# Grouped attention in pairs of heads: transposes and value products two steps behind the scores instead of one

## The chip, the cores and the metric

One core of one Trainium2 chip runs the whole program. The metric is the device time in microseconds (us), as the median of several runs; lower is better. Engines are called as in the profile: PE is the matmul engine (PEld its weight loads), DVE the vector engine, ACT the scalar engine, POOL GpSimd, SP the engine that issues the weight DMAs.

## What is computed

The program is a chain of two models over 512 tokens of width 1024. The first has two layers with feed-forward blocks, latent attention, a convolution and a long-filter mixer. The second has one layer whose attention part is the subject here:

```
for i in 4 query blocks of 128 tokens, for 16 heads in 4 groups:
  s_c = q_b . k_c * scale      -> masked softmax over 31 compressed keys
  s_s = q_b . k_s * scale      -> softmax over the selected blocks (here all blocks up to the query)
  s_w = q_b . k_w * scale      -> softmax over the window (here all keys up to the query)
  out = g0 * p_c v_c + g1 * p_s v_s + g2 * p_w v_w
y = gm0 * y_nsa + gm1 * y_rnn + gm2 * y_x ;  h = h + y @ w_o
```

Beside it stand the projections u @ w for the merge gates gm0 and gm2 and for the queries q, which need only u.

## The kernel before

The attention is `pairs`, written once for each engine: `pairs` on PE (L817 to L944), on ACT (L1595 to L1662) and on DVE (L2417 to L2502). The order of every engine is written out by hand and held together by counting semaphores; there is no planner. The loop runs over 32 steps. A step is one query block i = 0 to 3 of one pair of heads; eight pairs follow each other, so i runs 0, 1, 2, 3, eight times. The keys of block i are n = 128 (i + 1) long. In a step each of two heads ("units") has two parts, the selected and the windowed attention.

What the engines do in step s:

- PE: scores of step s into four PSUM banks (L856), after waiting that ACT has done the exponentials of step s - 1 and that the rotated queries are ready (`rope_done`, L853). In a step with i = 0 also the compressed scores (L848), before the others. Then the probabilities of step s - 1 are turned by transposes through one PSUM bank, `pair_turned`, four 128x128 blocks at a time ("a group": i + 1 groups in a step, L905). ACT copies each group to `pt2` (L1638) before the next one may be written. Behind the last group come the value products of step s - 1 (L936), in an i = 0 step behind the product with the compressed values (L928).
- In the gaps before, between and behind the groups, `project` (L861) puts chunks of the projections that run beside the attention. A chunk is three matmuls of 128x512 (L872, L874, L876) and one eighth of a block of weights. `CHUNKS` says how many chunks a step has: 4, 8, 8, 4 for i = 0, 1, 2, 3. `beside_at` derives from it in which step a block ends; a block of q then needs a rotation product (L916) and one of gm2 the product of the cross attention (L920), both put behind a middle group. They are called extras.
- DVE: adds the mask and takes the maxima of the scores of both units (L2451 to L2453), in an i = 0 step behind the four operations on the compressed scores (L2437 to L2443); takes the output of a finished pair (L2459, merged by L2887 and L2888); does the DVE part of the extras (L2467 to L2470 for q, which ends with `rope_done`; L2476 and L2477 for gm2); and last waits for the exponentials of this same step and scales the probabilities of both units (L2494 to L2499, semaphore `p_norm`).
- ACT: takes the ended projections (L1367), copies the turned groups, first half of them, then the exponentials of unit 0 (L1653, L1655), then the other half, then those of unit 1. An exponential waits for the maxima (`s_max`).
- POOL splits each block of weights into a high and a low part (L566, L571) when the product two blocks earlier is done (`gemm_done`).

The probabilities of a unit lie in one of four pairs of SBUF buffers (`prob2`), taken in turn. Behind the attention, ACT and DVE split y2 into `u_hi` (L2025) and `u_lo` (L2894) for the product with w_o; ACT leaves `pairs` only when its loop has passed all of its waits, among them the one for `pv_done` of the last value products (L1629 in its last turn).

## Time and profile before

| | |
|---|---|
| median of 3 runs | 3103.79 us (3103.06 to 3112.31) |
| span of the profiled execution | 3100.9 us |
| PE busy | 3033.2 us, 98% |
| PE weight loads busy | 2367.9 us, 76% |
| DVE busy | 1604.1 us, 52% |
| ACT busy | 726.0 us, 23% |
| POOL busy | 1908.6 us, 62% |
| granted clock of PE | 0.997 |
| attention in pairs | about 2373.5 to 2680.3 us |

The profiled execution's span lies 2.9 us under the median of the runs; the rest is around the span. Busy time of PE is modelled at the ends of the matmuls, so successive matmuls overlap in the rows: the start times tell more than the durations. Rows of a timeline give the start in us, the duration in us, the engine, the line, the operation and, in brackets, the idle time before it with what ended it.

### The profile page before, as it was taken

Reading aid. Unit: us, or ns where it says so; the run is one execution under the profiler, and the core shown is the slowest. Engines: PE = TensorE matmul, PEld = TensorE weight load, DVE = VectorE, ACT = ScalarE, POOL = GpSimd, SP = SyncE. Lnnn points to the kernel's source line nnn. Section 1 sums busy time; section 2 is a strip of 40 time slices with the busy share of each in tenths; the row PEclk is TensorE's granted clock in tenths of the full one; section 3 lists DMA queues with packets and bytes.
Section 4 is the critical chain, followed back from the end, with each engine's and each line's share of the span. In section 5 each row is a group of like instructions: output and inputs, shape, how many; then the busy total and the mean of one; then the engine's idle time right before and its main releaser. Section 6 shows DMA issues by size and latency. Waiting matters only on the chain.

```text
span 3100.9 us, 39044 instructions
## 1 busy us (share of the span) xinstructions
PE 3033.2 (98%) x14310; PEld 2367.9 (76%) x14310; DVE 1604.1 (52%) x2302; ACT 726.0 (23%) x1414; POOL 1908.6 (62%) x2079
## 2 busy tenths in 40 slices
PE   8999999999999999999999999999999999999998
PEld 6887866678888888786757888877777666778786
DVE  5424488853123432447885322256863888561524
ACT  3101022731001110111173100134332444320101
POOL 7867764057777776776414777766744333486875
PEclk9999999999999999999999999999999999999999
DMA  4322322012323232231301232323222111132322
GB/s 148 112 78 96 108 82 79 8 55 102 102 88 113 89 105 85 93 118 61 99 14 43 98 111 82 106 98 118 92 95 68 42 42 42 48 100 86 107 81 75
DMA packets 79691, 261.23 MB, mean 84 GB/s; under 512 B 16078, under 2 KB 19342, under 8 KB 78896
## 3 DMA queue, kind: packets, MB, share of 16 engines
q1 hardware_dynamic: 61488, 238.86, 23.3%
q10 hardware_dynamic: 18048, 20.27, 2.2%
q8 instruction: 101, 1.65, 0.2%
q14 instruction: 54, 0.44, 0.0%
HBM read 257.00 MB, written 2.10 MB: 84 GB/s over the span
## 4 chain that ended last, share of the span: by engine, by line
PE 43%; DVE 5%; ACT 1%; issue 1%; POOL 1%; DVEq 0%; ACTq 0%; POOLq 0%
PE psum L612 11%; PE psum L614 10%; PE psum L613 10%; PE psum L856 1%; PE psum L872 1%; PE psum L936 1%; PE psum L876 1%; PE psum L874 1%; DVE mx L2452 1%; DVE prob L2499 1%; PE psum L905 1%; PE psum L779 1%; DVE u_lo L2128 1%; PE psum L1286 0%; PE psum L1194 0%
## 5 line engine op out<-in xcount | busy, mean ns | idle before, releaser
L571 POOL TENSOR_TENSOR w_lo<-w_raw,w_hi 128x256 fp32r<-128x256 f32 (+2 forms) x1644 | 1417.4, 892 | 34.3
L566 POOL TENSOR_SCALAR w_hi<-w_raw 128x1024 fp32r<-128x1024 f32 (+2 forms) x411 | 472.7, 1150 | 1070.7 <-PE psum L614 665.8
L612 PE MATMUL psum<-u_hi,w_hi 128*128 128x512 f32 x2336 | 926.3, 397 | 25.6 <-DVE u_lo L2128 13.2
L614 PE MATMUL psum<-u_hi,w_lo 128*128 128x512 f32 x2336 | 910.4, 390 | 0.0
L613 PE MATMUL psum<-u_lo,w_hi 128*128 128x512 f32 x2336 | 909.8, 389 | 0.0
L612 PEld LDWEIGHTS psum<-u_hi,w_hi 128*128 128x128 f32 x2336 | 438.8, 188 | 149.3 <-issue 35.1
L614 PEld LDWEIGHTS psum<-u_hi,w_lo 128*128 128x128 f32 x2336 | 438.7, 188 | 92.5
L613 PEld LDWEIGHTS psum<-u_lo,w_hi 128*128 128x128 f32 x2336 | 439.1, 188 | 91.5 <-issue 3.3
L612 PE MATMUL psum<-h_hi,w_hi 128*128 128x512 f32 x960 | 374.7, 390 | 3.5 <-issue 3.5
L614 PE MATMUL psum<-h_hi,w_lo 128*128 128x512 f32 x960 | 373.7, 389 | 0.0
L613 PE MATMUL psum<-h_lo,w_hi 128*128 128x512 f32 x960 | 373.5, 389 | 0.0
L2251 DVE TENSOR_TENSOR htmp<-psum,rinv 128x512 f32<-128x512 f32 x88 | 60.8, 691 | 370.2 <-PE psum L614 370.2
L612 PEld LDWEIGHTS psum<-h_hi,w_hi 128*128 128x128 f32 x960 | 180.2, 188 | 46.7 <-issue 9.5
L1486 ACT ACTIVATE h_hi<-htmp 128x512 fp32r<-128x512 f32 (+1 forms) x120 | 75.9, 632 | 568.9 <-DVE htmp L2256 481.9
L614 PEld LDWEIGHTS psum<-h_hi,w_lo 128*128 128x128 f32 x960 | 180.2, 188 | 37.6
L613 PEld LDWEIGHTS psum<-h_lo,w_hi 128*128 128x128 f32 x960 | 180.2, 188 | 37.2
L2231 DVE SCALAR_TENSOR_TENSOR x<-psum,x 128x512 f32<-128x512 f32 x48 | 33.2, 692 | 329.8 <-PE psum L614 329.6
L2270 DVE TENSOR_TENSOR h_lo<-htmp,h_hi 128x512 fp32r<-128x512 f32 (+1 forms) x120 | 116.4, 970 | 107.1 <-ACT h_hi L1486 107.1
L1474 ACT ACTIVATE sg<-full 128x512 f32<-128x512 f32 x88 | 55.7, 632 | 438.0 <-DVE full L2248 437.8
L2248 DVE TENSOR_TENSOR full<-psum,rinv 128x512 f32<-128x512 f32 x88 | 60.8, 691 | 138.1 <-PE psum L614 137.8
L2110 DVE SCALAR_TENSOR_TENSOR x<-psum,x 128x512 f32<-128x512 f32 x56 | 38.7, 690 | 168.7 <-PE psum L614 158.0
L2531 DVE SCALAR_TENSOR_TENSOR tails<-conv_pad,cols,tails 128x512 f32<-128x512 f32 x120 | 118.4, 1011 | 1.8
(366 smaller groups left out, 3409.7 us busy)
## 6 DMA issues: line engine op xcount, KB each, us to landing
w_raw<-in_w SPq DMA_DIRECT2D x335, 512.0 KB, 3.3
w_raw<-in_w SPq DMA_DIRECT2D x48, 768.0 KB, 4.3
w_raw<-in_w SPq DMA_DIRECT2D x32, 640.0 KB, 3.9
w_c<-in_w_c ACTq DMA_DIRECT2D x2, 2048.0 KB, 8.4
x<-in_xt SPq DMA_DIRECT2D x2, 1024.0 KB, 7.8
decay<-in_decay ACTq DMA_DIRECT2D x16, 128.0 KB, 3.8
dft<-in_dft ACTq DMA_DIRECT2D x8, 256.0 KB, 4.5
idft<-in_idft ACTq DMA_DIRECT2D x4, 512.0 KB, 5.6
```

The costliest lines, as they stand in the source:

```text
L566: pool.tensor_scalar(hi, raw, 1.0, 1.0, ALU.mult, ALU.mult).then_inc(w_hi_ready, 1)
L571: ins = pool.tensor_tensor(lo[:, part], raw[:, part], hi[:, part].bitcast(F32), ALU.subtract)
L612: pe.matmul(out, hi[:, c, :], rhs_hi(c), start=(s == 0), stop=False)
L613: pe.matmul(out, hi[:, c, :], rhs_lo(c), start=False, stop=False)
L614: mm = pe.matmul(out, lo[:, c, :], rhs_hi(c), start=False, stop=(s == k - 1))
L1474: act.activation(sg[c % 2][:, :], full[c % 2][:, :], ACT.Silu).then_inc(gate_ready, 1)
L1486: act.activation(dst, htmp[c % 2][:, :], ACT.Copy).then_inc(h_hi_ready, 1)
L2110: dve.scalar_tensor_tensor(x[:, c, :], ring[m % 4][:, :], scale, x[:, c, :], ALU.mult, ALU.add).then_inc(taken[m % 4], 1)
L2248: dve.tensor_tensor(full[c % 2][:, :], ring[gate % 4][:, :], rinv[:, :], ALU.mult).then_inc(taken[gate % 4], 1)
L2251: dve.tensor_tensor(hid, ring[up % 4][:, :], rinv[:, :], ALU.mult).then_inc(taken[up % 4], 1)
L2270: dve.tensor_tensor(dst, htmp[c % 2][:, :], high.bitcast(F32), ALU.subtract).then_inc(h_ready, 1)
L2531: ins = dve.scalar_tensor_tensor(acc, src, c("conv_w", TAPS * t + tap), acc, ALU.mult, ALU.add)
```

## The change

- `BEHIND = 2`: on PE, ACT and DVE what used to handle step s - 1 (transposes, copies, value products) now handles step s - 2. The loops run to `steps + BEHIND` (one more on DVE).
- `prob2` gets a fifth and a sixth pair of buffers, in memory that is free in this stage (one of them is `sq[1]`, `htmp[1]`). The q blocks therefore all use `htmp[0]`.
- DVE scales the probabilities of step s - 1 directly behind the maxima of step s. Before, it scaled those of step s at the end of step s.
- `CHUNKS` becomes 8, 8, 6, 6 for the first pair, 6, 6, 8, 4 for the next six and 4, 4, 4, 0 for the last.

```
-CHUNKS = [c for p in range(8) for c in ((4, 8, 8, 4) if p < 7 else (4, 8, 4, 0))]
+CHUNKS = [c for p in range(8) for c in ((8, 8, 6, 6) if p == 0 else (6, 6, 8, 4) if p < 7 else (4, 4, 4, 0))]
+BEHIND = 2
...
+        prob2.append([mid(f"prob24{b}", [P, T], H_AT + (40 + 2 * b) * K1) for b in range(2)])
+        prob2.append([sq[1], htmp[1]])
...  # PE
-                for s in range(steps + 2):
+                for s in range(steps + BEHIND):
-                    last = [(units[2 * s - 2 + e], u0 + 2 * s - 2 + e) for e in range(2)] if 1 <= s <= steps else []
+                    old = 2 * (s - BEHIND)
+                    last = [(units[old + e], u0 + old + e) for e in range(2)] if old >= 0 else []
...
-                        if s == steps and g:
+                        if s >= steps and g:
                             hold(score_c, 3)
...
-                            pe.wait_ge(p_norm, p0 + parts_of(units, 2 * s - 2) + part + 1)
+                            pe.wait_ge(p_norm, p0 + parts_of(units, old) + part + 1)
...
-                                    mm = pe.matmul(out[:, :], rot[:, :], htmp[t % 2][:, :], start=True, stop=True)
+                                    mm = pe.matmul(out[:, :], rot[:, :], htmp[0][:, :], start=True, stop=True)
...  # ACT
-                            act.wait_ge(rope_done, w.rope - 1)
-                            take(htmp[t % 2][:, :], src[:, :], m)
+                            act.wait_ge(rope_done, w.rope)
+                            take(htmp[0][:, :], src[:, :], m)
...
-                    if s >= 2:
-                        act.wait_ge(pv_done, u0 + 2 * s - 2)
-                    groups = units[2 * s - 2]["i"] + 1 if 1 <= s <= steps else 0
+                    old = 2 * (s - BEHIND)
+                    if old > 0:
+                        act.wait_ge(pv_done, u0 + old)
+                    groups = units[old]["i"] + 1 if old >= 0 else 0
...  # DVE
-                for s in range(steps + 2):
-                    if s == steps + 1:
+                for s in range(steps + BEHIND + 1):
+                    if s == steps + BEHIND:
                         before_last()
...
+                    for e in range(2 if 1 <= s <= steps else 0):
+                        u, k = units[2 * s - 2 + e], u0 + 2 * s - 2 + e
+                        ...  the same sum, reciprocal and two scalings as below, of the step before
-                    if s >= 2 and units[2 * s - 3]["closes"]:
-                        dve.wait_ge(pv_done, u0 + 2 * s - 2)
+                    valued = 2 * (s - BEHIND)
+                    if valued > 0 and units[valued - 1]["closes"]:
+                        dve.wait_ge(pv_done, u0 + valued)
...
-                    for e in range(2 if s < steps else 0):
-                        u, k = units[2 * s + e], u0 + 2 * s + e
-                        ...
```

## Rows read from the trace of the kernel before

**Rows 1.** Stretch view of one pair; columns: us, busy of each engine (instructions), clock, DMA.
```profile
2488.50:2526.74 38.24, 37.77 (x246) 26.53 (x245) 31.59 (x73) 17.27 (x56) 12.15 (x15) 1.00 0.14 43
```
**Rows 2.** Waits, 2373 to 2682 us: who waited for whom, us in total, times, longest.
```profile
PEld psum L905 <- ACT pt L1638: 14.6, 26, 1.0
PE psum L905 <- ACT pt L1638: 3.4, 8, 0.7
```
**Rows 3.** Timeline of PE, 2490 to 2519 us.
```profile
2490.00 0.40 PE L876 MATMUL psum<-u_hi,w_lo 128*128 128x512 f32 x1
2490.78 0.66 PE L905 MATMUL psum<-ident,prob 128*128 128x128 f32 x4 [0.38 <-ACT pt L1638]
...
2491.50 0.39 PE L874 MATMUL psum<-u_lo,w_hi 128*128 128x512 f32 x1
...
2495.08 0.50 PE L872 MATMUL psum<-u_hi,w_hi 128*128 128x512 f32 x1
...
2503.34 1.56 PE L856 MATMUL psum<-k,q 64*128 64x384 f32 x8
...
2516.11 0.40 PE L876 MATMUL psum<-u_hi,w_lo 128*128 128x512 f32 x1
2516.55 0.66 PE L905 MATMUL psum<-ident,prob 128*128 128x128 f32 x4
...
2518.14 0.39 PE L874 MATMUL psum<-u_lo,w_hi 128*128 128x512 f32 x1
```
**Rows 4.** Chain that ended last, in order of time: start, us, what.
```profile
2490.24 0.50 ACT pt L1638
```
**Rows 5.** Timeline of DVE, 2497 to 2525 us.
```profile
2497.71 0.69 DVE L2887 SCALAR_TENSOR_TENSOR psum<-gm,psum 128x512 f32<-128x512 f32 x1
...
2501.36 0.63 DVE L2494 SCALAR_TENSOR_TENSOR sums<-e,cols,sums 128x1 f32<-128x1 f32 x1 [2.24 <-ACT prob L1655]
...
2503.06 0.21 DVE L2494 SCALAR_TENSOR_TENSOR sums<-e,cols,sums 128x1 f32<-128x1 f32 x1
...
2503.50 0.73 DVE L2499 TENSOR_SCALAR prob<-prob,ri,gates 128x256 f32<-128x256 f32 x2
2504.93 0.43 DVE L2451 TENSOR_TENSOR psum<-psum,causal 128x256 f32<-128x256 f32 x1 [0.69 <-PE psum L856]
...
2507.92 0.16 DVE L2453 SCALAR_TENSOR_TENSOR nb<-mx,floors 128x2 f32<-128x2 f32 x1
...
2518.11 0.68 DVE L2467 TENSOR_TENSOR sq<-htmp,cosq 128x512 f32<-128x512 f32 x1
...
2519.44 0.69 DVE L2470 TENSOR_TENSOR q<-psum,sq 128x512 f32<-128x512 f32 x1
...
2523.91 1.18 DVE L2499 TENSOR_SCALAR prob<-prob,ri,gates 128x512 f32<-128x512 f32 x2
2525.01 0.42 DVE L2437 TENSOR_TENSOR psum<-psum,cmask 128x256 f32<-128x256 f32 x1
```
**Rows 6.** Timeline of POOL, one split of a block of weights.
```profile
2499.86 2.81 POOL L571 TENSOR_TENSOR w_lo<-w_raw,w_hi 128x256 fp32r<-128x256 f32 x4
```
**Rows 7.** Timeline of PE at the start of the stage.
```profile
2379.33 1.14 PE L856 MATMUL psum<-k,q 64*128 64x256 f32 x8 [0.72 <-ACT prob L1655]
```
**Rows 8.** Timeline of PE, last step with scores and the two behind it.
```profile
2664.87 0.66 PE L905 MATMUL psum<-ident,prob 128*128 128x128 f32 x4
...
2669.77 1.53 PE L936 MATMUL psum<-pt,v 128*64 128x128 f32 x24 [0.69 <-ACT pt L1638]
2671.36 0.63 PE L905 MATMUL psum<-ident,prob 128*128 128x128 f32 x4
...
2676.76 1.97 PE L936 MATMUL psum<-pt,v 128*64 128x128 f32 x32 [0.69 <-ACT pt L1638]
...
2686.61 0.50 PE L612 MATMUL psum<-u_hi,w_hi 128*128 128x512 f32 x1 [1.27 <-DVE u_lo L2894]
```
**Rows 9.** Timeline of ACT, behind its last copy of the stage.
```profile
2678.80 3.76 ACT L2025 ACTIVATE u_hi<-y 128x512 fp32r<-128x512 f32 x7 [2.09 <-PE psum L936]
```

More of the change, by code:

```diff
@@ L1599, in pairs @@
                 turns = turns_before = 0
-                for s in range(steps + 2):
+                for s in range(steps + BEHIND):
                     ended, extras, starts = beside_at(s)
@@ L1647, in pairs @@
                             j, n_ = k % 8, u["n"]
-                            keep, sc = u["keep"][k % 4], score[e]
+                            keep, sc = u["keep"][k % len(prob2)], score[e]
                             act.wait_ge(s_max, k + 1)
-                            if s >= 2:
+                            if s > BEHIND:
                                 act.wait_ge(g_turned, turns_before)
@@ L2423, in pairs @@
                 prob_rows = prob_c[:, :].rearrange("p (t n) -> p t n", n=CPAD)
-                for s in range(steps + 2):
-                    if s == steps + 1:
+                for s in range(steps + BEHIND + 1):
+                    if s == steps + BEHIND:
                         before_last()
@@ L2455, in pairs @@
                            .then_inc(s_max, 1)
-                    if s >= 2 and units[2 * s - 3]["closes"]:
-                        dve.wait_ge(pv_done, u0 + 2 * s - 2)
+                    for e in range(2 if 1 <= s <= steps else 0):
+                        u, k = units[2 * s - 2 + e], u0 + 2 * s - 2 + e
+                        j, n = k % 8, u["n"]
+                        dve.wait_ge(exp_done, p0 + parts_of(units, 2 * s - 2 + e + 1))
+                        link(dve.scalar_tensor_tensor(sums[:, j, 1:2], e0[:, j, 0:1], col("npad", None, u["i"]),
+                                                      sums[:, j, 1:2], ALU.mult, ALU.add))
+                        link(dve.reciprocal(ri[:, j, 0:2], sums[:, j, 0:2]))
+                        for b in range(2):
+                            keep = u["keep"][k % len(prob2)][b][:, 0:n]
+                            dve.tensor_scalar(keep, keep, ri[:, j, b:b + 1], u["gate"][:, b:b + 1], ALU.mult,
+                                              ALU.mult).then_inc(p_norm, 1)
+                    valued = 2 * (s - BEHIND)
+                    if valued > 0 and units[valued - 1]["closes"]:
+                        dve.wait_ge(pv_done, u0 + valued)
                         take_tile(w.item - i0, pair_out[:, :]).then_inc(o_taken, 1)
@@ L2466, in pairs @@
                         if kind == "q":
-                            step(dve.tensor_tensor(sq[0][:, :], htmp[t % 2][:, :], cosq[:, :], ALU.mult))
+                            step(dve.tensor_tensor(sq[0][:, :], htmp[0][:, :], cosq[:, :], ALU.mult))
                             dve.wait_ge(aux_done, a + 1)
```

13 lines of the change are left out of this document (2 added, 11 removed).

## The prediction, made before the changed kernel ran

> **What bounds the kernel now.** I read the busy shares first: PE is busy 98% of the span at full clock, so only time in which PE waits can be won, plus its ends. The stretch view of one pair of heads [rows 1] says the same of this stage: a pair takes 38.24 us, PE is busy 37.77 of them, DVE 31.59, ACT 17.27. DVE is loaded to 83% but is no bound by its sum. Then the waits [rows 2]: in the whole stage of some 307 us PE and its weight loads wait for the copy L1638 before transposes 14.6 us in 26 waits; no row names a scaling (L2499) as what released PE. So the wait that a second step of distance takes away by name does not show. What can be won is indirect.
>
> To see what the waits are worth I use start times [rows 3]. A projection matmul is followed by the next thing 0.23 us later when nothing is missing (spacing of the rows between 2490.78 and 2491.50 and of their like). Two kinds of wait stand in a full pair:
> - Ping-pong through the one bank: transposes, one chunk, transposes. From 2516.11 it goes on at 2516.55, 0.44 us, so 0.21 is lost. This happens wherever one chunk alone stands between two groups and no extra; before, twice in a pair (once in the i = 3 step, once in the i = 0 step; the latter's like of the row stands 8 us later).
> - A late copy: from 2490.00 to 2490.78, so 0.55 is lost. The chain runs through that copy at 2490.24 [rows 4]. ACT had come late to it because the exponentials of unit 0 stand before it, these waited for the maxima, and the maxima stood behind the scalings of the i = 3 step on DVE: the last of those runs from 2523.91 for 1.18, and only at 2525.01 does the compressed part begin, some two us after the scores were there [rows 5]. Once in a pair.
> Sum 0.97 us for each of seven pairs. Waits before value products lose under 0.1 each, and I leave them out on both sides. At the start the second step's scores wait 0.72 for exponentials [rows 7]. At the end the last matmul of the first w_o tile comes 1.27 late, seen from PE, at 2686.61 [rows 8].
>
> **The work is the same.** PE, ACT and DVE execute the same instructions in both kernels but for a few fillers (L623) in the drain, which run while PE waits for a copy. No DMA is added; SP and POOL keep their order. So the time changes by the waits alone. I go through them in order.
>
> **Start.** Step 0 gets eight chunks instead of four, 2.8 us more work (4 x 3 x 0.23) in front of the scores that waited 0.72. The wait goes: -0.7.
>
> **A full pair.** PE now turns i = 2, 3, 0, 1 in the steps with the scores of i = 0, 1, 2, 3. With 6, 6, 8, 4 chunks the gaps hold 1, 2, 1, 2 in the i = 0 step, 1, 1, 1, 1, 2 in the i = 1 step, 2, 3, 3 in the i = 2 step and 1, 1, 2 in the i = 3 step. The extras move: a q block ends for the i = 2 step and a gm2 block for the i = 3 step, so the two steps with most groups have none.
> - Ping-pong: once in the i = 0 step and three times in the i = 1 step; in the i = 3 step the gm2 product fills the gap. 4 x 0.21 = 0.84 instead of 0.42.
> - The late copy of 0.55 goes, since the maxima of the i = 0 step start with their scores. What is late next is the third copy in the i = 1 step. The exponentials of unit 0 stand before it on ACT and begin when the second copy ends; the copy starts some 0.4 us after its group is turned. That costs about 0.24 beyond the ping-pong, an estimate from the 1.0 us that a unit's exponentials of 256 columns take.
> - **The rotation of q.** Scores of the i = 3 step wait for `rope_done` (L853). Before, the q extra stood in the i = 3 step on a DVE that had nothing else before it than the maxima. Now DVE does, in the i = 2 step, in this order: maxima, both scalings of the step before, the output of the finished pair, then the rotation, and PE's next scores stand behind it. From the rows [rows 5]: 0.1 from the first chunk to the masks; masks and maxima of 384 columns 2504.93 to 2508.08, 3.15; two scalings of 256 columns at 1.17 each (2503.06 to 2504.23), 2.35; the output, two operations of 0.69 with a gap, 1.41; the rotation 2518.11 to 2520.13, 2.02. Sum 9.03. PE's own work in that step, first chunk to next scores [rows 3]: 2495.08 to 2503.34, 8.26, plus the rotation product, which stretches transposes-to-second-matmul from 0.72 (2490.78 to 2491.50) to 1.59 (2516.55 to 2518.14), 0.86. Sum 9.12. The margin is 0.1 us, less than a semaphore's way. I take 0.15 lost.
> Sum 0.84 + 0.24 + 0.15 = 1.23 instead of 0.97: +0.26, times 7 is +1.8.
>
> DVE gains something that PE does not see: scalings beside a split of POOL take longer. In [rows 5] the first unit takes 1.70 (2501.36 to 2503.06) while POOL works until 2502.67 [rows 6], the second 1.17 behind it. With the new places the splits fall beside the scalings of i = 3 only, so DVE's busy time in a pair should go from 31.6 to about 29.5.
>
> **Drain.** Before, from the last scores to the end of the value products it is 2664.87 to 2678.7 (1.95 behind 2676.76), 13.8 us [rows 8]: 6.5 for the step's own three groups and 7.3 for the four groups of i = 3, at 1.35 a group. Now three rounds stand there. The first (two groups, with the gm2 product) cannot end before the copy that stands behind the exponentials of unit 0: the value products start 4.9 after the scores as at 2669.77, and take 1.0, together 5.9. The second, three groups at 1.35 and 1.5, is 5.5. The third is 7.3. Sum 18.7, which is 4.9 more. Of that, 1.9 is work that was done in an earlier step before (two groups of 0.44 and 1.0 of products); so 3.0 more is lost. The chunks that left the last pair are work of the first now and count nothing.
>
> **Behind the stage.** ACT no longer passes a wait for the last value products before `u_hi`: its last turn waits for those of the step before. In [rows 9] it sat 2.09 us for that. DVE's low parts and the last tile follow it, so the last `u_lo` comes 2.0 earlier against the products and the 1.43 lost before 2686.61 (2684.95 + 0.23 to 2686.61; 1.27 in the idle column) goes. -1.4. The fillers before the w_o product cover the rest, so its start does not move.
>
> **Sum.** -0.7 + 1.8 + 3.0 - 1.4 = +2.7 us. On the profiled execution: 3100.9 + 2.7 = 3103.6; the median stands 2.9 above it: 3106.5 us.
>
> The Trainium skill, "Perfetto Trace Analysis", Optimization Strategy, says that the same gap repeating on the engine that should be full can mean too little SBUF or PSUM for the next tile. The trace agrees with it, and it speaks against this change: the gap that repeats, 0.21 us, is at the one PSUM bank, and the change adds SBUF buffers.
>
> **The rivals.**
> - *The gaps close.* With DVE early, ACT makes its copies on time and the third copy and the rotation cost nothing; the ping-pong is partly hidden. Then a pair loses 0.42 instead of 0.97: -3.9 for seven, sum -3.9 - 0.7 + 3.0 - 1.4 = -3.0, 3100.8 us. For it: DVE's relief. Against it: the gaps of one chunk are in the new plan as before. Chance 0.2.
> - *The rotation becomes the bound.* If DVE's sequence in the i = 2 step is longer than 9.12 by 1.0 to 1.5 us, PE waits that long in each of seven pairs: 7 to 10.5 in place of the 1.05 that the forecast holds for it. That is 3112.5 to 3116, middle 3114 us. It decides from the point at which one more scaling of that step falls beside a split (0.5 each by rows 5) or the two operands of L2467 are held up. For it: the margin of 0.1. Against it: the split before it ends at about the first masks, and the next starts near the end of the eighth chunk, when the rotation has nearly begun. The Trainium skill, "SBUF — State Buffer", Who interferes with whom, says that a DVE instruction with two SBUF inputs is shut out for the whole of a POOL instruction that reads SBUF. No row here shows L2467 beside POOL; by that rule the middle of this rival would be the time if the split began before it. Chance 0.14.
> - *A saving of most waits at once.* All waits of the pairs go (-6.8), the start and the end as above and the drain costs 3.0: -5.9, 3097.9 us. Chance 0.06. To get under 3094.5 the drain would have to cost nothing as well.
> - *The change is not what it says* (the distance is there but nothing moves): it would be 3103.8 with the drain's +3.0 and the end's -1.4, inside the forecast's range.
>
> **How the numbers follow.** The forecast, waits exchanged for waits, has 0.6: 3106.5, own range 3102 to 3110. The range for 8 in 10 reaches over the second case and into the third: 3099 to 3114. A difference of 0.3% is 9.3 us, about what a measurement of this kernel can tell from none. All that PE loses in this stage, start and end together, is some 15 us, so faster by more than that has 0.05; slower by more needs the rotation case at its middle or above, 0.13; same 0.82.
>
> **What would show it.** In the trace after: no wait at the second step's scores; transposes with one chunk between them still 0.44 behind the last chunk; PE's scores in the i = 3 steps with or without a wait for DVE L2470 (the rotation case); DVE busy per pair near 29.5; the drain 18 to 19 us; no wait before the last matmuls of the first w_o tile. If a full pair takes under 37.9 us the second case is right; over 39.2, the third. The prediction fails if PE's work itself changes its pace, which the sum excludes.

## The result, and the profile after

| | before | after |
|---|---|---|
| median | 3103.64 us (3102.44 to 3112.31, 9 runs) | 3117.99 us (3109.68 to 3121.04, 9 runs) |
| ratio to before | | 1.0035, 95% interval 1.0024 to 1.0046 |
| span of the profiled execution | 3100.9 us | 3116.7 us |
| granted clock of PE, whole span | 0.997 | 0.994 |

The change makes the kernel slower by 0.35%, and the median of 3117.99 us lies outside the forecast range of 3099 to 3114 us. The page of the kernel after, its first lines (engine, busy time, share of the span, instructions):

```profile
span 3116.7 us, 39066 instructions
PE 3045.6 (98%) x14322; PEld 2378.8 (76%) x14322; DVE 1583.2 (51%) x2302; ACT 725.3 (23%) x1414; POOL 1905.8 (61%) x2079
```

PE is busy for 12.4 us more with twelve matmul records more, all of them fillers of the drain. Most of the busy time that came is not work but pace. So the first comparison is by start times and not by busy shares. I read where the first scores of every pair and the w_o product start, in both traces:

| us | before | after | difference |
|---|---|---|---|
| first scores of the stage start at | 2372.40 | 2382.01 | +9.6 |
| first pair | 34.23 | 31.63 | -2.6 |
| second pair | 38.24 | 42.32 | +4.1 |
| third to seventh pair, each | 38.24 | 38.07 | -0.2 |
| last pair to first w_o matmul | 44.23 | 52.32 | +8.1 |
| w_o matmul to the end of the span | 420.6 | 418.1 | -2.6 |

The sum is +15.8, which is the difference of the spans. Three places hold it: something ahead of the stage, the seam of the first two pairs, and the last pair. The first, second and last pair must be read together, since chunks, a product for gm2 and a step's transposes and products moved between them: +9.6 for the three, by chance the same figure as the +9.6 ahead of the stage.

**Ahead of the stage.** Stretch view of the kernel after, then of the kernel before, at the products that make the memory's keys and values, some 140 us ahead of the attention (columns as in [rows 1]; the granted clock is the third number from the end):

```profile
2234.00:2238.00 4.00, 2.75 (x25) 2.57 (x23) 3.96 (x4) 0.38 (x1) 3.92 (x4) 1.00 0.44 135
2238.00:2242.00 4.00, 4.00 (x22) 4.00 (x22) 4.00 (x5) 0.00 (x0) 3.99 (x4) 0.52 0.31 117
```
```profile
2234.00:2238.00 4.00, 2.75 (x24) 2.57 (x24) 3.96 (x5) 0.38 (x1) 3.92 (x5) 1.00 0.43 133
2238.00:2242.00 4.00, 3.74 (x34) 3.59 (x33) 4.00 (x5) 0.23 (x1) 4.00 (x4) 1.00 0.19 76
```

Up to 2238 the two agree, PE's idle time too; the kernel after is 0.43 us behind there. PE had waited twice just before (timeline of PE, kernel after):

```profile
2232.26 0.35 PE L615 MATMUL psum<-mem_hi,w_hi 128*128 128x256 f32 x1 [1.38 <-POOL w_lo L574]
...
2236.62 0.30 PE L1226 MATMUL psum<-w_hi,mem_hi 128*128 128x128 f32 x1 [1.25 <-POOL w_lo L574]
```

Then the clock after falls to half, 1.2 GHz, and stays there for 20.5 us, while it stays at 2.4 GHz before. Nothing of the change touches this part. Behind it the kernel after is 9.5 us late, so the stretch cost 9.1 of the 9.6 us at the head of the table, and whether the change has a hand in it is a question for the experiments.

**A full pair.** The same view of one pair of the kernel after, the counterpart of [rows 1]:

```profile
2493.70:2531.77 38.07, 37.89 (x248) 26.45 (x246) 29.03 (x73) 17.05 (x56) 11.90 (x15) 1.00 0.13 43
```

38.07 us where 38.24 stood, and DVE 29.03 where 31.59 stood. The steady part won 0.17 us a pair; the forecast had it lose 0.26.

**The waits that are new.** From the waits of the stage (who waited for whom, us in total, times, longest):

```profile
PEld psum L909 <- ACT pt L1643: 15.5, 33, 1.5
```

This is the copy of [rows 2], with seven waits more: a full pair has four where it had three, and the drain five where it had four. The two large waits are seen in PE's timeline. Kernel after, the second pair and then the last pair, in its i = 2 step:

```profile
2423.84 0.50 PE L876 MATMUL psum<-u_hi,w_hi 128*128 128x512 f32 x1 [2.44 <-DVE y L2494]
...
2665.48 0.50 PE L876 MATMUL psum<-u_hi,w_hi 128*128 128x512 f32 x1
...
2669.28 0.40 PE L880 MATMUL psum<-u_hi,w_lo 128*128 128x512 f32 x1
2673.22 2.07 PE L932 MATMUL psum<-pt_c,v_cmp 64*128 64x512 f32 x2 [3.55 <-DVE y L2894]
2675.22 1.12 PE L940 MATMUL psum<-pt,v 128*64 128x128 f32 x8
2676.27 3.06 PE L860 MATMUL psum<-k,q 64*128 64x512 f32 x8
```

L932 is the product with the compressed values. It opens the bank of the new pair's output and waits for `o_taken`: DVE must have taken the output of the pair before. DVE in the same step:

```profile
2665.58 0.43 DVE L2456 TENSOR_TENSOR psum<-psum,causal 128x256 f32<-128x256 f32 x1 [3.33 <-PE psum L860]
...
2669.10 0.74 DVE L2470 TENSOR_SCALAR prob<-prob,ri,gates 128x256 f32<-128x256 f32 x2
2669.75 0.21 DVE L2465 SCALAR_TENSOR_TENSOR sums<-e,cols,sums 128x1 f32<-128x1 f32 x1
2670.00 0.17 DVE L2467 RECIPROCAL ri<-sums 128x2 f32<-128x2 f32 x1
2670.20 1.64 DVE L2470 TENSOR_SCALAR prob<-prob,ri,gates 128x256 f32<-128x256 f32 x2
2671.76 0.68 DVE L2893 SCALAR_TENSOR_TENSOR psum<-gm,psum 128x512 f32<-128x512 f32 x1
2672.48 0.69 DVE L2894 SCALAR_TENSOR_TENSOR y<-psum,y 128x512 f32<-128x512 f32 x1
```

The output (L2893, L2894) stands behind masks, maxima and both scalings and ends 7.6 us after the first mask. In a full pair PE reaches L932 7.5 us after its first chunk, with eight chunks and the rotation product before it. In the last pair there are four chunks and no rotation: PE is there after 4.2 us and waits 3.55. What follows runs at half clock, as the durations say (3.06 us for the scores L860 at 2676.27, 1.99 for the same shape elsewhere) and the stretch view of the kernel after:

```profile
2672.00:2679.00 7.00, 5.78 (x18) 2.40 (x18) 1.13 (x2) 0.00 (x0) 1.78 (x3) 0.54 0.26 77
```

In the second pair the waiting instruction is the first matmul of a new block (L876 at 2423.84). Its bank still holds the product for gm2, and DVE frees it only behind the four operations on the compressed scores, the maxima and the scalings of the longest step, i = 3. With 8, 8, 6, 6 chunks the block for gm2 is finished in the i = 3 step, so its product (L924, 2418.39) falls into the i = 0 step behind it, the one step in which DVE has all of this in front.

### The profile page after: what moved, and what is told of

The parts are those of the page before. It is cut to its first block, busy times and chain, and to the rows that moved or that the text cites. A ratio compares the mean times of both kernels' runs of the same rounds, so it can differ in the third digit from the quotient of the medians.

```text
span 3116.7 us, 39066 instructions
## 1 busy us (share of the span) xinstructions
PE 3045.6 (98%) x14322; PEld 2378.8 (76%) x14322; DVE 1583.2 (51%) x2302; ACT 725.3 (23%) x1414; POOL 1905.8 (61%) x2079
## 4 chain that ended last, share of the span: by engine, by line
PE 46%; DVE 3%; ACT 1%; issue 1%; POOL 0%; DVEq 0%; ACTq 0%; POOLq 0%
PE psum L615 11%; PE psum L617 10%; PE psum L616 10%; PE psum L876 1%; PE psum L860 1%; PE psum L940 1%; PE psum L880 1%; PE psum L878 1%; PE psum L909 1%; PE psum L1226 1%; PE psum L782 1%; DVE u_lo L2133 1%; PE psum L1290 0%; PE psum L1198 0%; PE psum L924 0%
```

## Experiments

The runs were made in four groups, each beside the kernel before on the same chip; its medians there were 3103.12, 3103.07, 3103.15 and 3109.72 us (29, 35, 35 and 28 runs). The first group holds the runs up to "old chunks"; the second the scalings in the old place, the two banks and the fillers ahead; the third the last pair, all repairs and the early exit; the fourth the fillers at the start of the stage. "Changed kernel" is the kernel after. Ratios are to the kernel before. The times of several kernels fall into two groups some 8 to 10 us apart, which the runs with fillers below explain. The start-time table of the experiments (us; first, second, one of the third to seventh pair, last pair to first w_o matmul):

| kernel | first | second | steady | last | stage |
|---|---|---|---|---|---|
| before | 34.23 | 38.24 | 38.24 | 44.23 | 307.9 |
| after | 31.63 | 42.32 | 38.07 | 52.32 | 316.6 |
| output first | 33.18 | 42.32 | 38.08 | 47.17 | 313.1 |
| first pair 8, 8, 8, 4 | 33.22 | 38.08 | 38.11 | 51.45 | 313.3 |
| both | 34.78 | 38.11 | 38.10 | 47.16 | 310.5 |
| old chunks | 36.61 | 47.05 | 46.4 to 50.4 | 56.5 | 387.2 |
| scalings in the old place | 31.51 | 40.36 | 38.10 | 47.05 | 309.5 |
| last pair 2, 2, 8, 0 | 31.62 | 42.35 | 38.10 | 47.26 | 311.7 |
| both and two banks | 34.71 | 38.10 | 38.10 | 43.62 | 306.9 |

### Output ahead of the scalings

The theory: the last pair waits because the output stands behind the scalings on DVE. The rival: the drain alone is that much longer.

```
# DVE, in pairs: moved up, between the maxima of step s and the scalings of step s - 1
+                    valued = 2 * (s - BEHIND)
+                    if valued > 0 and units[valued - 1]["closes"]:
+                        dve.wait_ge(pv_done, u0 + valued)
+                        take_tile(w.item - i0, pair_out[:, :]).then_inc(o_taken, 1)
+                        w.item += 1
                     for e in range(2 if 1 <= s <= steps else 0):
```

> The changed kernel, but DVE takes the output of a finished pair before the two scalings of the step before, instead of behind them. Theory A (the loss sits at the last pair: with four chunks instead of eight in its i = 2 step PE reaches the compressed value product before DVE has taken the output, waits 3.5 us, and runs the next 6.8 us at half clock): the wait falls to about 0.6 us, the half clock there goes, and the span drops by 5 to 6.5 us against the changed kernel's run of the same kind; no other stretch moves by more than 0.5 us. Theory B (the loss is the longer drain and the busier bank of the transposes, the wait is a detail): at most 3 us, and the half clock stays away only by chance.

Measured: 3108.04 us (3105.13 to 3117.8, 12 runs), ratio 1.0014 [1.0002, 1.0025]. The last pair took 47.17 us instead of 52.32. Timeline of PE in this kernel:

```profile
2662.32 1.12 PE L932 MATMUL psum<-pt_c,v_cmp 64*128 64x512 f32 x2 [0.43 <-DVE y L2894]
...
2663.96 1.99 PE L860 MATMUL psum<-k,q 64*128 64x512 f32 x8
```

The wait is 0.43 instead of 3.55, and L860 is at full clock (1.99). So the wait cost 5.15 us, the half clock behind it included. The wait in the second pair stayed, with 2.45 us, and so did the 42.32.

### First pair with 8, 8, 8, 4 chunks

```
-((8, 8, 6, 6) if p == 0 else ...
+((8, 8, 8, 4) if p == 0 else ...
```

> The changed kernel with 8, 8, 8, 4 chunks for the first pair instead of 8, 8, 6, 6. The first gm2 block then ends one step earlier and its product no longer stands in an i = 0 step in which DVE first has maxima and the longest scalings to do. Theory A (a seam between two chunk patterns costs 2.4 us): PE's wait for DVE's y in the second pair goes, and the first two pairs together take 2.0 to 2.5 us less. Theory B (DVE is simply late there): the wait reappears at another instruction within the pair, and the two pairs together keep their 74 us within 0.5.

Measured: 3109.21 us (3105.44 to 3117.79, 11 runs), ratio 1.0012 [1.0, 1.0025]. The second pair took 38.08 us, and no wait for L2494 is left in it; the first pair took 1.6 more, since the product for gm2 (L924) now stands in it, at 2409.69 in this trace, and not in the second, at 2418.39 in the changed kernel. So for the two pairs together it is 71.30 us against 73.95: the seam cost 2.65 us, the wait of 2.44 and little else. The last pair was slow as in the changed kernel, 51.45, with the same wait of 3.54. This profiled execution, one of the slow ones (3114.89 us), has the 20.5 us at half clock from 2238 us too. The two waits are independent of each other.

### Both

> Both edits: output taken before the scalings, and 8, 8, 8, 4 chunks for the first pair. Theory A: the two repairs add up, 7 to 9 us under the changed kernel; without a half-clock stretch ahead of the attention the span comes to 3099 to 3101 us, level with the kernel before or 1 us under it, the drain's 3 us being what keeps it from more. Theory B (both waits only hide a loss spread over the pairs): it stays 3 us or more above the kernel before.

Measured: 3104.32 us (3101.46 to 3111.5, 12 runs), ratio 1.0002 [0.9991, 1.0013]. Stretch view of one pair of this kernel:

```profile
2485.00:2523.10 38.10, 37.92 (x248) 26.44 (x248) 29.03 (x72) 17.04 (x55) 11.91 (x15) 1.00 0.13 43
```

With the two waits gone the kernel is level with the one before, as far as this can be told. The stage took 310.5 us against 307.9, and 1.7 of those 2.6 us came back behind it (from the first w_o matmul to the start of the last norm's product 404.69 us, before 406.43).

### Distance of two with the old chunks

This tells whether the new distribution of chunks is a part of the change or a by-product.

```
-CHUNKS = ... ((8, 8, 6, 6) if p == 0 else (6, 6, 8, 4) if p < 7 else (4, 4, 4, 0))]
+CHUNKS = ... ((4, 8, 8, 4) if p < 7 else (4, 8, 4, 0))]
```

> The changed kernel with the chunk numbers of the kernel before (4, 8, 8, 4 and 4, 8, 4, 0). Theory A (the new numbers are needed, since step i = 1 now turns the four groups of i = 3 and i = 0 the three of i = 2): the q extra falls into the i = 3 step and the gm2 extra into i = 0 with the bank freed late by DVE, so PE waits some 2 us for DVE's y in every pair: 38.1 becomes 39 to 41 us a pair, the span 8 to 18 us more than the changed kernel. Theory B (numbers matter only through the copy ping-pong): within 0.5 us a pair of 38.07.

Measured: 3183.31 us (3178.74 to 3189.08, 5 runs), ratio 1.0252 [1.0236, 1.0269]: 80 us more than before, 65 more than the changed kernel. That is far beyond the 8 to 18 us that I had expected, and the wait that I had expected, for the gm2 bank, is not the one that came. Waits of the stage, and 50 us of it in the stretch view:

```profile
PE psum L852 <- DVEq L2489: 31.1, 7, 4.7
PE psum L932 <- DVE y L2894: 18.7, 7, 3.5
```
```profile
2500.00:2550.00 50.00, 42.80 (x243) 29.57 (x242) 31.74 (x71) 16.26 (x54) 12.42 (x15) 0.86 0.10 32
```

DVEq is DVE's queue, and the wait at L852 is the one for `rope_done`. So this is the mechanism of the rival "the rotation becomes the bound", in another place: the q block ends where its rotation stands, in the i = 3 step, behind the scalings of the i = 2 step on DVE. These run beside a split of POOL here, and so does the first operation of the rotation, the one with two operands in SBUF (L2484, in the prediction L2467): it took 1.20 to 1.21 us in all seven, and 0.68 to 0.69 in every other profiled run. The wait for the output is there in every pair too. PE has eight chunks in that step but no rotation product, and DVE needs longer: its scalings of 256 columns take 2.06 and 1.31 us where 0.74 is seen undisturbed. 49.8 us of waits in seven pairs would be 7.1 a pair; the pairs took 8 to 12 us more than 38.1. Most of the rest is half clock: 0.86 is granted in these 50 us, and behind the waits there are twelve stretches of 3.4 to 6.8 us at half clock. So the new distribution is a part of the change, without which the distance of two costs 80 us.

### Scalings in the old place

The changed kernel with distance two and its chunks, but each step's scalings at the end of that step on DVE, as before the change.

```
 # DVE, at the end of the loop body
-                    for e in range(2 if 1 <= s <= steps else 0):   # behind the maxima, of step s - 1
+                    for e in range(2 if s < steps else 0):         # last in the step, of step s
```

> The changed kernel with DVE's scalings back at the end of their own step, as in the kernel before; distance, buffers and chunks as changed. Theory A (the 0.17 us a pair that the change wins come from the maxima no longer standing behind the scalings of the long i = 3 step): a pair takes 38.3 to 39 us instead of 38.07, with the late copy back in the steps of the scores of i = 0; the output and the q rotation come earlier in DVE's order, so the 3.5 us wait of the last pair falls to under 1.5. Theory B (what is won comes from the distance): a pair stays at 38.1 and the whole run gets 2 to 4 us shorter by the last pair alone.

Measured: 3104.79 us (3101.5 to 3115.74, 12 runs), ratio 0.9998 [0.9985, 1.001]. A steady pair took 38.10, the same as with the scalings moved. The last pair took 47.05 and L932 waited 0.5 us in it; the seam's matmul (L876) waited 0.46, and the first two pairs took 71.87 us together, 0.6 above those with 8, 8, 8, 4. So the second part of the change, the scalings behind the next maxima, wins nothing that I can see (if it won something, a pair was to take 38.3 to 39 us without it), and it is what put the output and gm2 behind the scalings. Without it both new waits shrink to 0.5 us each, with no other repair.

### More chunks just ahead of the output wait in the last pair

A second proof of the same wait from PE's side: the last pair's twelve chunks as 2, 2, 8, 0, nothing changed on DVE.

```
-else (4, 4, 4, 0))]
+else (2, 2, 8, 0))]
```

> The changed kernel with 2, 2, 8, 0 chunks for the last pair instead of 4, 4, 4, 0, all else as changed. Theory A (the wait for the output stands where PE has too few chunks before it): the wait of 3.5 us and the half clock behind it go; but the four groups of the i = 1 step stand with two chunks among them and the three of the i = 0 step too, 4 to 5 more ping-pongs bare of cover at 0.7 to 0.9 each: net 1 to 4 us under the changed kernel. Theory B (DVE is late by itself): the wait stays above 2 us.

Measured: 3110.27 us (3105.5 to 3114.77, 12 runs), ratio 1.0018 [1.0007, 1.0029]. The last pair took 47.26 us, and no wait at L932 is left. With PE arriving later or DVE earlier the result is the same 47.2; the wait is settled from both sides.

### Two banks for the transposes of the drain

What remains of the cost is the drain. In both kernels its groups go at 1.35 us each, one transposing and copying after the other through one bank. Kernel "both", with every second group of the drain going to a bank of scores that is no longer used, and without the fillers between the groups:

```
+                        dst, free = pair_turned, turns
+                        if s >= steps:
+                            if turns % 2 == 0:
+                                dst = drain_turned           # banks[5]
+                                pe.wait_ge(exp_done, p0 + parts_of(units, 2 * steps))
+                            free = turns - 1 if s > steps or g else turns
+                        pe.wait_ge(g_taken, free)
```

> The kernel with output first and 8, 8, 8, 4 chunks for the first pair, and in the two steps behind the last scores the groups turned alternately through the transposes' bank and a score bank that is free by then; the fillers there are left out. Theory A (the drain's loss is the one bank: 1.35 us a group where PE needs 0.45): seven groups at some 0.7 to 0.8 each, the drain 3 to 4 us shorter, the run 3097 to 3099 us where the kernel before takes 3103. Theory B (ACT's copies bound the drain, not the bank): under 1.5 us gained.

Measured: 3107.06 us (3098.53 to 3111.12, 12 runs), ratio 0.9999 [0.9987, 1.0012]; the runs lie in two groups, five at 3098.5 to 3100.4 and seven at 3107 to 3111.1. Timeline of PE in this kernel, from the end of the scores to the last products:

```profile
2664.14 0.66 PE L914 MATMUL psum<-ident,prob 128*128 128x128 f32 x4
...
2677.16 1.97 PE L945 MATMUL psum<-pt,v 128*64 128x128 f32 x32 [0.70 <-ACT pt L1649]
```

15.0 us from the first transposes to the end of the last products; in "both" the same stretch is

```profile
2663.45 0.66 PE L909 MATMUL psum<-ident,prob 128*128 128x128 f32 x4
...
2680.01 1.97 PE L940 MATMUL psum<-pt,v 128*64 128x128 f32 x32 [0.69 <-ACT pt L1643]
```

18.5 us. The second bank is worth 3.5 us here, and the last pair is 43.62, below the 44.23 of before. What hides it in the median is the two groups of times.

### Fillers ahead of the memory's products

The kernel before and the changed kernel, each with fillers (small matmuls whose result nothing reads, L623 before, L626 after) where PE waits for splits of weights, 1.4 and 1.25 us each, just ahead of 2238 us. A third wait, 0.44 us in the kernel before, gets two. They are 14 in all, 28 records in the trace. Nothing else changes.

```
+                out = open_bank(m)
+                hold(out, 6 * k)
-                multiply(n, open_bank(m)[:, 0:MEM], KC, ...
+                multiply(n, out[:, 0:MEM], KC, ...
...
                 out = open_bank(m)
+                hold(out, 2 if k else 6)
                 pe.wait_ge(w_split, n + 1)
```

> The kernel before, with 14 small filler products in front of PE's three waits for split weights in the memory key and value products, 130 us ahead of the attention. Of 29 runs of the kernel before, 10 lay 8 us above the others; a run of the changed kernel shows 20.5 us at half clock there from 2238 us. Theory A (the 8 us are that stretch of half clock, which starts or not after these short waits and has nothing to do with the change): nearly all runs fall within 3101 to 3105 us, and the 8 us group is gone or halved. Theory B (the 8 us have another cause): the share of runs at 3110 to 3112 stays near a third.

> The changed kernel with the same fillers far ahead of the attention. Theory A: the runs come together at 3107 to 3114 us, without the group at 3117 to 3121, so its median falls from 3118 to about 3110 while the lowest time stays; what is left above the kernel before is 5 to 7 us, the change's own. Theory B (the median's 14 us are the change's): the median stays at 3115 or more.

Measured: the kernel before with them 3101.73 us (3100.95 to 3103.31, 12 runs), ratio 0.9988 [0.9978, 0.9997]; the changed kernel with them 3111.14 (3108.43 to 3112.73, 12 runs), ratio 1.0017 [1.0007, 1.0026]. Stretch view of the former at the place of the half clock:

```profile
2234.00:2238.00 4.00, 4.00 (x37) 3.93 (x36) 4.00 (x4) 0.38 (x1) 3.92 (x4) 1.00 0.42 131
2238.00:2242.00 4.00, 4.00 (x36) 3.89 (x36) 4.00 (x4) 0.38 (x1) 4.00 (x5) 1.00 0.10 36
```

Of the kernel before alone, 10 of 29, 14 of 35, 10 of 35 and 16 of 28 runs lay above 3108 us, 50 of 127; with the fillers none of 12 did. The times have nothing between 3104.02 and 3109.52, and the mean granted clock parts them the same way: 0.994 or 0.995 in all 50, 0.997 or 0.998 in the other 77. No upper execution of the kernel before was profiled; the three kernels without these fillers whose profiled execution has such a mean clock (the changed one, the one with 8, 8, 8, 4 chunks and the one with the scalings in the old place) all have the 20.5 us at half clock there, and no other has. So the upper group of times is this stretch at half clock, the change did not bring it into the program, and the fillers take it out of both. Between the two kernels with fillers the difference is 9.4 us, where I had expected 5 to 7, and this is the price of the change as it stands. Of the 14.3 us between the medians some 5, an estimate from these two differences, belong to the chance of that stretch. In the profiled execution of the changed kernel with fillers the first matmul behind the wait for gm2 starts at half clock:

```profile
2417.47 0.79 PE L876 MATMUL psum<-u_hi,w_hi 128*128 128x512 f32 x1 [2.45 <-DVE y L2497]
...
2417.20:2420.60 3.40, 3.13 (x10) 2.10 (x12) 1.84 (x6) 0.00 (x0) 1.52 (x3) 0.50 0.25 63
```

and its second pair took 43.72 instead of 42.32, 1.4 more.

### All repairs together, with either place of the scalings

First both repairs, two banks and the fillers; then the same with the scalings in the old place.

> All repairs of the changed kernel together: output before the scalings, 8, 8, 8, 4 chunks first, two banks in the drain, and the fillers 130 us ahead of the attention. If the parts add up: the fillers take the group at 3107 to 3111 us away, the median comes to 3097 to 3099 us, 3 to 4 us under the kernel before with the same fillers (3101.7), with an interval clear of 1. If two steps of distance are worth nothing at all and only the drain repair and the earlier u_hi count, the same number comes out, so the pair time must tell: 38.1 against 38.25.

> The same with DVE's scalings back at the end of their own step. The theory that the scalings behind the next maxima bring nothing at distance two: within 1 us of the run before it in this list, a pair at 38.1. The rival (they help where DVE is full): 1 to 3 us slower.

Measured: 3100.89 us (3097.93 to 3102.11, 12 runs), ratio 0.9985 [0.9976, 0.9994]; and 3101.77 us (3097.11 to 3103.85, 12 runs), ratio 0.9989 [0.998, 0.9998]. The steady pairs are the same 38.09 in both. This is the second time that the place of the scalings makes no difference that can be told. I had expected 3097 to 3099 us. Single runs were that fast, the two profiled ones among them (3097.93 and 3097.11), and neither of these has half clock in the stage; others took up to 3103.85. That led to the fillers at the start of the stage below.

### The kernel before with the early exit of ACT

The change has one gain that needs no second step of distance: ACT leaves `pairs` without the wait for the last value products, so `u_hi` starts earlier. Kernel before with fillers and this alone:

```
-                    if s >= 2:
+                    if 2 <= s <= steps:
                         act.wait_ge(pv_done, u0 + 2 * s - 2)
```

> The kernel before with the fillers, and ACT no longer waits for the last value products when it leaves the attention, which the changed kernel does by its loop's new end. Theory: the 1.27 us idle before the last matmuls of the first w_o tile goes, the run 1.2 to 1.6 us under the kernel before with fillers alone (3101.7): 3100.1 to 3100.5, maybe one more where the last norm product falls into full clock. Rival: the next w_o tile's residual sum on DVE is late instead and under 0.5 us comes out.

Measured: 3100.87 us (3100.28 to 3101.97, 12 runs), ratio 0.9986 [0.9977, 0.9995], 0.9 below the same kernel without it (3101.73), which ran in another group. In the traces the stretch from the first w_o matmul to the last norm's product is 405.03 us against 406.41, 1.4 less, which is the price in the forecast. And it stands beside the kernel with all repairs, measured in the same group at 3100.89: at this point the distance of two with every repair wins nothing over the distance of one with the exit alone.

### Fillers at the start of the stage

Every kernel so far may start the stage at half clock, 3.4 or 6.8 us of it, behind two waits of 0.77 and 0.72 us for ACT's gates. Three kernels get fillers there: the one with all repairs, the kernel before with early exit, and the changed kernel, each with its fillers of above.

```
+            hold(out, 5)          # ahead of the gates' transposes
             wait_taken(pe, src)
...
                 steps = len(units) // 2
+                hold(score_c, 4)  # at the head of pairs
```

> All repairs and the fillers 130 us ahead, plus nine small fillers in PE's two waits for ACT just before the attention. Suspect (half clock at the start of the attention makes the groups): no half-clock stretch at 2370 us, the runs together within 1.5 us at 3097 to 3098.5. Rival (the groups have another cause, such as the drain without fillers): the groups at 3098 and 3101.5 stay.

> The kernel before with the fillers ahead, ACT's early exit and the same nine fillers. Suspect: little to win, since PE waits for exponentials in the second step anyway, which takes up what half clock cost: 0 to 1 us under 3100.9. If so the repaired kernel beats it by 2 to 3 us. Rival: it gains as much as the repaired kernel, and two steps of distance bring nothing.

> The changed kernel with the fillers ahead and the same nine fillers. Suspect: its median falls from 3111.1 to 3108 or 3109, so that its own loss against the kernel before with fillers (3101.7) is 6 to 7 us, as the one trace said; the rest of its spread comes from the half clock behind the 3.5 us wait of the last pair. Rival: it stays at 3111.

Measured, in this order: 3097.15 us (3096.52 to 3098.39, 11 runs), ratio 0.9971 [0.9961, 0.9981]; 3100.06 (3098.99 to 3100.61, 12 runs), 0.9981 [0.9971, 0.9991]; 3109.9 (3107.56 to 3111.25, 12 runs), 1.001 [1.0, 1.002]. These ratios are to a kernel before whose median in this group of runs was 3109.72, since more than half of its runs met the half clock; between the three themselves the comparison is clean. The changed kernel is 9.8 us slower than the repaired kernel before; I had expected 6 to 7, from one trace. The distance of two with all repairs is 2.9 us faster than the repaired kernel before and is the best version here, with a highest run of 3098.39, below every run of the two kernels compared. How much of this belongs to the distance is not shown: the second bank in the drain was given to this kernel alone, and the kernel before, whose drain has seven groups at the same 1.35 us, was not run with one. What the bank does not touch, the second to seventh pair, is 1.0 us shorter in the traces (228.5 against 229.5).

## Why the prediction was wrong, step by step

**Start, -0.7.** The wait before the second step's scores is gone as said, but the time is not. Its share has to be worked out. A stretch of 3.4 us at half clock at the start costs 1.55 us in the kernels with the distance of two (first pair 33.18 against 31.63, and 34.78 against 33.22) and 0.64 in the one before (34.23 against 33.59 in the kernel before with all fillers), where a wait for exponentials stood behind it and took up the rest: it is 1.68 us at full clock and 0.72 [rows 7] behind the half clock. Without half clock the stage would be 309.0 us in "both" (310.5 less 1.55) and 307.3 before, 1.7 more. Six steady pairs give 0.9 of gain and the drain 2.8 of loss (below), which leaves about -0.2 for the start; and with half clock at the start, as in "both" and in the profiled run before, it is +0.7. The wait that I took for idle time had hidden a slow start.

**A full pair, +0.26.** Measured -0.17. The ping-pong was right: with one chunk between, the groups come 0.17, 0.21, 0.15 and 0.30 us late in a pair of the kernel after, 0.83 in sum where the forecast has 0.84. The two terms that I added for the new order, 0.24 for a third copy and 0.15 for the rotation, make up the difference: without them the step would have said 0.84 - 0.97 = -0.13. The rotation was the closest call, 9.03 against 9.12 us. The trace after, DVE and then PE in an i = 2 step:

```profile
2438.41 0.43 DVE L2456 TENSOR_TENSOR psum<-psum,causal 128x256 f32<-128x256 f32 x1 [5.80 <-PE psum L860]
...
2441.48 0.21 DVE L2465 SCALAR_TENSOR_TENSOR sums<-e,cols,sums 128x1 f32<-128x1 f32 x1
...
2442.58 0.21 DVE L2465 SCALAR_TENSOR_TENSOR sums<-e,cols,sums 128x1 f32<-128x1 f32 x1
...
2443.68 0.69 DVE L2893 SCALAR_TENSOR_TENSOR psum<-gm,psum 128x512 f32<-128x512 f32 x1
...
2446.33 0.69 DVE L2487 TENSOR_TENSOR q<-psum,sq 128x512 f32<-128x512 f32 x1
```
```profile
2438.31 0.50 PE L876 MATMUL psum<-u_hi,w_hi 128*128 128x512 f32 x1
...
2447.44 1.99 PE L860 MATMUL psum<-k,q 64*128 64x512 f32 x8
```

PE's side is 9.13, as computed. DVE's is 8.71, from the first chunk to 2447.02, and not 9.03. The operations took what was forecast. But the sum added durations, and each of the four later parts starts 0.08 or 0.09 us before the row ahead of it ends: a unit's scalings with their sum and reciprocal come every 1.10 us, where I had taken 1.17 from start to end. So the margin is 0.4 us, not 0.1, and no split of POOL lies beside the scalings in this step to take it away. The rotation rival did not come true in the changed kernel. DVE's busy time went to 29.03, forecast 29.5.

**The second pair, not in the sum.** The forecast took the first pair for eight chunks more in step 0 and nothing else. It never asked in which step each block of 8, 8, 6, 6 ends. The product for gm2 falls into the i = 0 step there and nowhere else, it is freed behind DVE's longest queue, and PE waits 2.44 us. Cost: 2.65 us, and 1.4 more where the clock falls behind it.

**Drain, +3.0 (18.7 us).** Right: 18.5 us measured in "both", and 18.1 in the changed kernel itself. It is 4.7 above the 13.8 of before, of which 1.9 is moved work: +2.8, forecast +3.0.

**The last pair's wait, not in the sum.** This is the step that failed most, and the number for it stood in the prediction. DVE's order in the i = 2 step was written down, and up to the end of the output it sums to 0.1 + 3.15 + 2.35 + 1.41 = 7.0 us. I held it against PE's way in a full pair only, and there only against the next scores. In the last pair PE's way to L932 is four chunks and two groups of transposes, 4.2 us. That is a wait of 2.8 us by the prediction's own terms, and it was 3.55: the second unit's scalings took 1.64 us instead of 0.74, beside POOL's work on a block of weights, which began at 2669.84, and the overlaps of the rows give 0.2 back. The waits at value products had been dropped with "under 0.1 each, left out on both sides"; that was read from the old order and carried over to the new one, in which another instruction stands ahead of the one that releases. With the half clock behind it: 5.15 us.

**Behind the stage, -1.4.** The mechanism is right, the size a little small: no wait is left before the last matmuls of the first w_o tile ([rows 8] had 1.27), and the stretch from w_o to the last norm is shorter by 1.74 in "both". Another 0.95 behind it is the last norm's product, at half clock in the profiled execution before and not after (2.05 against 1.10 us). That part is chance: it took 1.10 in the kernel before with fillers ahead and 2.05 in the changed kernel with 2, 2, 8, 0 chunks. The exit alone, added to the kernel before, brought 1.4 in the traces and 0.9 between the medians.

**The clock, not in the sum.** The forecast took PE's own pace as given and named a change of it as what would make it fail. It came in twice: behind the new waits, as a part of their price, and 20.5 us of it ahead of the stage, in the profiled execution. I took the 2.9 us between span and median as the whole relation to the median. But the three times shown, 3103.06 to 3112.31, held two groups of runs, and one of them was that stretch. The forecast's range should have counted it.

With the two waits out (kernel "both") the prediction is the same +2.7, and the measured difference is +1.2 between the medians (3104.32 against 3103.12) and +0.3 between the spans. That the sum is near is partly luck, since its errors go both ways: the pairs were priced 2.7 too dear (+1.8 against -0.9), the start 1.4 too cheap (-0.7 against +0.7). What made the prediction wrong is two waits that it didn't look for, and the clock. The account of the profiled difference of +15.8: +9.6 ahead of the stage, +2.65 and +5.15 for the two waits, +2.6 for the stage of "both" less 1.55 for the half clock at its start that the changed kernel did not meet, -2.6 behind the stage.

**What stays open.** Six of the nine runs of the changed kernel lie above 3117 us and must hold the stretch at half clock, if the profiled one is like them, where the kernel before meets it in 50 of 127 runs. The instructions up to there are the same. The runs show that it can be taken out and what it costs, not why it came more often.

## What to carry to other kernels

When work is moved by a step, list for every instruction that releases a bank or buffer what now stands ahead of it on its engine, and hold its end against the arrival of the waiting instruction in each kind of step: the first and the last rounds, with fewer chunks between, are where a wait appears that a steady round does not show. A change of distance and the distribution of the side work over the steps are one change: with the old distribution this one cost 80 us, with the new one 14, with two repairs of single lines nothing that can be told, and only with a second bank in the drain and fillers in two places did it win, 2.9 us. When durations of a trace are summed to a chain, take the starts instead: rows of one engine overlap, and four overlaps of 0.08 us made a margin of 0.4 us look like 0.1. And where times lie in two groups, find out what parts them before a forecast is made against their median.

## What the runs showed of the hardware

**Short waits can cost the clock, and then more than themselves.** Ahead of the 20.5 us at half clock PE had been at full clock and had waited for splits of weights twice, 1.38 and 1.25 us. With the same waits the kernel before kept its clock in one profiled execution and, by times and mean clock, lost it in 50 of 127 runs; the price was 8 to 10 us. Fourteen small fillers in the place of the waits took it away in all of 12 runs. A wait of 3.55 us for the output was followed by 6.8 us at half clock in two profiled executions and by 3.4 in two; one of 2.44 to 2.46 us for gm2 by none in three and by 3.4 us in two.

The Trainium skill, "TensorE: Matmul & The Clock Gate", A second HAM failure mode, tells of a kernel in which short idle times of PE between groups of matmuls make the clock go back and forth while the median matmul stays at its full-speed duration. The traces here agree in kind: 98% busy and a mean clock of 0.994 to 0.998 hide stretches of 3.4 to 20.5 us at half clock.

**A filler can be faster than nothing.** The kernel before with 14 fillers more (3101.73) beat itself (3103.07) in the same group, and with early exit and nine more at the start it got to 3100.06, in another group, with all 12 runs within 1.6 us.

**DVE beside POOL.** The two scalings of a unit with 256 columns took 0.73 to 0.74 us with POOL idle, and 0.91, 1.64 and 2.06 beside its work on a block of weights; their small neighbour of one column (L2465) 0.21 and up to 1.08. The first operation of the rotation took 0.68 to 0.69 us in 16 profiled runs and 1.20 to 1.21 in the one that puts it beside a split, 0.5 us more, not the length of the whole split (3.45 us).
